# Expert weights loaded in runs of two rows, and a reordered end of the up product, in a two-layer expert and recurrent model on one core

## The edit

Every expert load now gives a partition two neighbouring rows of the matrix, 8 KB that lie together, where it gave one row of 4 KB: row `a * 256 + 2 * p + j` goes to partition `p`, place `2 * a + j`. To match, the stationary columns of the gather and of the fold product are taken at every second column (`paired`), and the gains and shifts of the gathered columns are rearranged once a layer, by eight small products (four for the gain, four for the shift) into one bank and one copy to `PAIRED`. In the second block the transposes of the last hidden tiles (`turn_hidden(5, ...)`) come after the first two part products of place 1 in place of those of place 0; VectorE forms the down sums of place 0 before the part products of the last column group are taken up, and those of places 1 and 2 around the last product of gate and up, ahead of `hidden_sums(5, ...)`.

```diff
--- before.py
+++ after.py
@@ -299,6 +299,11 @@
         AFF = m["aff"].rearrange("p (t e) -> p t e", t=4)
         POS = m["lam_rows"][:, 0:64].rearrange("p (t e) -> p t e", t=4)
         SMALL = m["small"]
+        PAIRED = SMALL[:, 58:90].rearrange("p (j g a s) -> p j g a s", j=2, g=2, s=2)
+
+        def paired(row, k):
+
+            return row.rearrange("p (a n j) -> p a j n", n=P, j=2)[:, k // 2, k % 2, :]
 
         block = ctx.enter_context(nc.Block())
         pe = Count("tensor", nc.tensor)
@@ -578,12 +583,17 @@
             def expert_rows_of(l, q):
 
                 w = A[("exp_w_gate", "exp_w_up", "exp_w_down")[q // 2 % 3]]
-                return w[l, q // 6, (q % 2) * CN:(q % 2 + 1) * CN, :].rearrange("(k p) n -> p k n", p=P)
+                return w[l, q // 6, (q % 2) * CN:(q % 2 + 1) * CN, :]
+
+            def load_rows(to, rows, what):
+
+                eng.dma_start(to.rearrange("p (a j) n -> p a j n", j=2),
+                              rows.rearrange("(a p j) n -> p a j n", p=P, j=2)).then_inc(sem[what], 16)
 
             def expert_load(l, q):
 
                 s = EXPERT_SLOTS[l][ring_turn(l, q) % RING]
-                eng.dma_start(wide[s], expert_rows_of(l, q)).then_inc(sem[f"chunk{s}"], 16)
+                load_rows(wide[s], expert_rows_of(l, q), f"chunk{s}")
 
             def first_expert_loads(l):
 
@@ -601,7 +611,7 @@
                     k = 0
                     for part in extra_parts(x):
                         n = part.shape[1]
-                        eng.dma_start(part, expert_rows_of(l, RING + x)[:, k:k + n, :]).then_inc(sem[f"extra{x}"], 16)
+                        load_rows(part, expert_rows_of(l, RING + x)[k * P:(k + n) * P, :], f"extra{x}")
                         k += n
                     if x == 0:
                         j, q = turns.pop(0)
@@ -1228,6 +1238,14 @@
                     ada_fold(11, DENSE)
                     yield
                     gate_rows(1)
+                    u = bank_for(DENSE)
+                    for j in range(2):
+                        for half in range(2):
+                            for g, cols in enumerate((GAIN[1], SHIFT[1])):
+                                last = mm(U(u)[64 * half:64 * half + 64, 16 * j + 8 * g:16 * j + 8 * g + 8],
+                                          ident.rearrange("p (n j) -> p j n", j=2)[:, j, :],
+                                          cols.rearrange("p (a h) s -> p h a s", h=2)[:, half], start=True, stop=True)
+                    last.then_inc(full[u % BANKS], 1)
                     yield
 
                 def route(s):
@@ -1255,7 +1273,7 @@
                         for j in range(4):
                             k = 4 * i + j
                             for t in range(2):
-                                last = mm(U(u)[:, j * P:(j + 1) * P], XN[:, 2 * s + t, k * P:(k + 1) * P],
+                                last = mm(U(u)[:, j * P:(j + 1) * P], paired(XN[:, 2 * s + t, :], k),
                                           sel(2 * s + t)[:, 0, :], start=(t == 0), stop=(t == 1))
                         last.then_inc(full[u % BANKS], 1)
                         gathered_units.append(u)
@@ -1319,7 +1337,7 @@
                             for j, parts in enumerate((GATE_PARTS, UP_PARTS)):
                                 for i in range(4):
                                     last = mm(U(u)[:, (4 * j + i) * M:(4 * j + i + 1) * M],
-                                              parts[:, c, i * P:(i + 1) * P], FOLD[M], start=True, stop=True)
+                                              paired(parts[:, c, :], i), FOLD[M], start=True, stop=True)
                                     if held[0]:
                                         release(last)
                             last.then_inc(full[u % BANKS], 1)
@@ -1658,7 +1676,7 @@
                     sums = lambda i: (lambda place: down_sum(place, i, FF_TILES[DOWN_ORDER[place]] // 2))
                     down_part("p1", h_tile(0, 1), weights(0, 0), places)
                     down_part("p2", h_tile(1, 1), weights(1, 0), places)
-                    if places[0] == 0:
+                    if places[0] == 1:
                         turn_hidden(5, [0, 1])
                     nc.tensor.wait_ge(sem["w_sums"], pe.due("w_sums", 4 * len(places) - 1))
                     down_part("p7", h_sum(1), weights(0, 1), places)
@@ -1706,7 +1724,7 @@
             e.eng.wait_ge(full[u % BANKS], e.uses(u))
             for j, (k, s) in enumerate(items):
                 o, i = into[:, k, :, 32 * s:32 * s + 32], U(u)[:, j * P:(j + 1) * P].rearrange("p (e c) -> p e c", e=4)
-                g, b = GAIN[1][:, k, s:s + 1], SHIFT[1][:, k, s:s + 1]
+                g, b = (PAIRED[:, k % 2, i_row, k // 2, s:s + 1] for i_row in range(2))
                 if e is ac:
                     ins = nc.scalar.activation(o, i, ACT.Identity, scale=g, bias=b)
                 else:
@@ -1935,6 +1953,8 @@
                     ac.unit(2, lane=DENSE)
                     yield
                     ac.unit(lane=DENSE)
+                    u = ac.unit(lane=DENSE)
+                    nc.scalar.wait_ge(free[u % BANKS], ac.uses(u))
                     yield
 
                 def route(s):
@@ -2221,9 +2241,8 @@
                     nc.scalar.wait_ge(free[u_gate % BANKS], ac.uses(u_gate))
                     row(part[1], part[1], ACT.Silu, "gate_silu")
                 u_first = ac.unit()
-                ac.unit()
+                ac.unit(6)
                 turned_hidden(5, [0, 1])
-                ac.unit(5)
                 row(SS2[:, 62:63], ones[:, 0:1], ACT.Sqrt, "scalar_step")
                 landed(u_first)
                 frees(nc.scalar.copy(PARTS[0][0], U(u_first)[:, :]), u_first)
@@ -2603,6 +2622,8 @@
                     step(v.memset(SMALL[:, 90:91], 0.0), "mod_ready")
                     yield
                     rows_of_gate(1)
+                    u = landed(dv.unit(lane=DENSE))
+                    frees(v.tensor_copy(SMALL[:, 58:90], U(u)[:, 0:32]), u)
                     yield
 
                 def route(s):
@@ -3045,12 +3066,12 @@
                     up_sums(i, 3)
                     if i:
                         hidden_sums(i - 1, turned)
+                    if i == len(FF_WIDTHS) - 1:
+                        down_sums(0)
                     u_p7, u_p5, u_p6, u_p3, u_p4 = [dv.unit() for _ in range(5)]
                     landed(u_p5)
                     if i + 1 < len(FF_WIDTHS):
                         up_sums(i + 1, 0)
-                    else:
-                        down_sums(0)
                     landed(u_p6)
                     frees(tt(part[1], part[1], U(u_p6)[:, 0:n], ALU.add), u_p6)
                     step(tt(part[2], part[1], U(u_p5)[:, 0:n], ALU.add))
@@ -3059,8 +3080,6 @@
                     frees(tt(part[3], part[1], U(u_p5)[:, 0:n], ALU.add), u_p5)
                     if i + 1 < len(FF_WIDTHS):
                         up_sums(i + 1, 1)
-                    else:
-                        down_sums(1)
                     landed(u_p3)
                     frees(tt(part[2], part[2], U(u_p3)[:, 0:n], ALU.add), u_p3)
                     nc.vector.wait_ge(sem["gate_silu"], dv.due("gate_silu"))
@@ -3069,11 +3088,13 @@
                         up_sums(i + 1, 2)
                     landed(u_p4)
                     frees(tt(part[1], part[1], U(u_p4)[:, 0:n], ALU.add), u_p4)
-                u_p1, u_p2, turned, u_p7, u_p5, u_p6, u_p4, u_p3 = [dv.unit() for _ in range(8)]
+                u_p1, u_p2, u_p7, u_p5, u_p6, u_p4, u_p3, turned = [dv.unit() for _ in range(8)]
+                down_sums(1)
                 nc.vector.wait_ge(sem["gate_silu"], dv.due("gate_silu"))
                 step(tt(part[1], part[1], part[3], ALU.mult), "hid_ready")
+                down_sums(2)
                 hidden_sums(5, [turned])
-                for place in range(2, 6):
+                for place in range(3, 6):
                     down_sums(place)
 
                 p1, with_p6, with_p7 = PARTS[0][0], PARTS[0][1], PARTS[0][2]
```

## What the kernel has to compute

```python
def expert_choice_ffn(x, router_w, wg, wu, wd):
    bn, n, _ = x.shape
    cap = CAPACITY_FACTOR * n // N_EXPERTS            # 2 * 256 // 16 = 32
    aff = jax.nn.softmax(jnp.einsum('bnd,de->bne', x, router_w).astype(jnp.float32), axis=-1)
    gate, idx = lax.top_k(aff.transpose(0, 2, 1), cap)
    bidx = jnp.arange(bn)[:, None, None]
    xg = x[bidx, idx]
    hid = jax.nn.silu(jnp.einsum('becd,edf->becf', xg, wg)) * jnp.einsum('becd,edf->becf', xg, wu)
    o = jnp.einsum('becf,efd->becd', hid, wd) * gate[..., None].astype(x.dtype)
    return jnp.zeros_like(x).at[bidx, idx].add(o)

# in each layer of the first block; exp_w_* are (2, 16, 1024, 1024) float32
    x = x + g2 * expert_choice_ffn(rms_norm(x, norm2_g[l]) * (1.0 + sc2) + sh2,
                                   router_w[l], exp_w_gate[l], exp_w_up[l], exp_w_down[l])
```

## Where the time went without the edit

| | |
|---|---|
| time, median of 3 runs (lowest to highest) | 3023.22 us (3022.17 to 3023.78) |
| profiled execution: its time, its span | 3017.21 us, 3015.0 us |
| granted TensorE clock, mean | 0.955 of full speed |
| busy: TensorE products / weight loads | 2769.8 us (92%) / 1542.1 us (51%) |
| busy: VectorE / ScalarE / GpSimd | 1188.0 us (39%) / 590.4 us (20%) / 74.6 us (2%) |
| data moved | 670.21 MB in 231807 packets, mean 222 GB/s |
| queue of SyncE | 653.28 MB in 224848 packets, 57.4% of 16 engines' span |
| chain that ended last | PE 67%, DMA 20%, DVE 6%, SPq 3%, ACT 2%, issue 2% |

### Profiler output for the unedited kernel

The page is one execution under the profiler, slowest core; times in us unless marked ns, Lnnn a source line. Parts: engine busy times, 40 slices in busy tenths (PEclk is TensorE's granted clock), DMA queues, the critical chain, the costliest instruction groups (busy, mean ns, idle before and its releaser), DMA issues.

```text
span 3015.0 us, 31181 instructions
## 1 busy us (share of the span) xinstructions
PE 2769.8 (92%) x12416; PEld 1542.1 (51%) x12416; DVE 1188.0 (39%) x2158; ACT 590.4 (20%) x1159; POOL 74.6 (2%) x125
## 2 busy tenths in 40 slices
PE   6998789999989998987777999999999999999998
PEld 3455554434334555433322586664454686664453
DVE  2545532222325453111111343343665444344674
ACT  1143211111101242101010114240110213330110
POOL 2100000000001000000000000001000000000000
PEclk9999889999999997988898999999999999999999
DMA  9414249999998346999999543224434432314341
GB/s 281 126 57 156 84 177 390 409 409 409 409 409 273 126 147 251 391 409 409 409 409 409 202 140 112 84 84 142 166 140 154 167 140 84 112 61 163 140 181 70
DMA packets 231807, 670.21 MB, mean 222 GB/s; under 512 B 8112, under 2 KB 18664, under 8 KB 231664
## 3 DMA queue, kind: packets, MB, share of 16 engines
q1 hardware_dynamic: 224848, 653.28, 57.4%
q0 software_dynamic: 6816, 14.94, 2.0%
HBM read 667.09 MB, written 2.90 MB: 222 GB/s over the span
## 4 chain that ended last, share of the span: by engine, by line
PE 67%; DMA 20%; DVE 6%; SPq 3%; ACT 2%; issue 2%; POOL 0%; DVEq 0%; ACTq 0%; POOLq 0%
DMA ring<-in_exp_w_up_dram 19%; PE bank L900 18%; PE bank L1585 8%; PE bank L1481 8%; PE bank L912 8%; PE bank L1645 4%; PE bank L1499 4%; PE bank L314 3%; PE bank L1121 3%; SPq L586 2%; PE bank L1173 1%; PE bank L1060 1%; PE bank L1321 1%; PE bank L1082 1%; PE bank L942 1%
## 5 line engine op out<-in xcount | busy, mean ns | idle before, releaser
L912 PE MATMUL bank<-ring,arena 128*64 128x512 f32 (+1 forms) x2992 | 598.1, 639 | 125.1 <-DMA ring<-in_exp_w_up_dram 100.9
L912 PEld LDWEIGHTS bank<-ring,arena 128*64 128x64 f32 (+1 forms) x2992 | 174.2, 129 | 528.9 <-issue 423.7
L900 PE MATMUL bank<-ring,arena 128*128 128x512 f32 (+1 forms) x764 | 318.1, 576 | 1.2 <-ACT arena L442 1.2
L1481 PE MATMUL bank<-ring,arena 128*128 128x512 f32 x640 | 296.0, 593 | 0.0
L1585 PE MATMUL bank<-ring,arena 128*128 128x512 f32 (+1 forms) x672 | 267.1, 557 | 3.8 <-issue 3.3
L900 PEld LDWEIGHTS bank<-ring,arena 128*128 128x128 f32 x764 | 144.5, 191 | 165.3 <-issue 163.2
L900 PE MATMUL bank<-arena,ring 128*128 128x256 f32 x1024 | 222.7, 379 | 0.0
L900 PEld LDWEIGHTS bank<-arena,ring 128*128 128x128 f32 x1024 | 193.5, 189 | 29.0 <-issue 0.9
L2658 DVE COPY arena<-bank 128x512 f32<-128x512 f32 x64 | 44.3, 692 | 404.1 <-PE bank L912 403.1
L1585 PEld LDWEIGHTS bank<-ring,arena 128*128 128x128 f32 x672 | 126.6, 190 | 137.6 <-issue 134.9
L1481 PEld LDWEIGHTS bank<-ring,arena 128*128 128x128 f32 x640 | 111.7, 191 | 91.8 <-issue 91.8
(11 more groups left out here) (341 smaller groups left out, 2807.0 us busy)
## 6 DMA issues: line engine op xcount, KB each, us to landing
ring<-in_exp_w_down_dram SPq DMA_DIRECT2D x64, 2048.0 KB, 20.7
ring<-in_exp_w_up_dram SPq DMA_DIRECT2D x63, 2048.0 KB, 23.8
ring<-in_exp_w_gate_dram SPq DMA_DIRECT2D x60, 2048.0 KB, 23.6
ring<-in_w_in_dram SPq DMA_DIRECT2D x42, 2048.0 KB, 7.7
ring<-in_ada_w_dram SPq DMA_DIRECT2D x24, 2048.0 KB, 11.4
ring<-in_w_ffn_up_dram SPq DMA_DIRECT2D x20, 2048.0 KB, 8.0
ring<-in_w_ffn_down_dram SPq DMA_DIRECT2D x10, 2048.0 KB, 8.1
ring<-in_w_out_dram SPq DMA_DIRECT2D x8, 2048.0 KB, 10.1
```

Of the source, the lines that this page charges most:

```text
L900: last = mm(o, lhs(k), rhs(k), start=start and k == 0, stop=stop and k == kt - 1)
L912: last = mm(U(us[c])[g * rows:(g + 1) * rows, :], lhs(k), rhs(i, c), start=(k < parts), stop=(k >= KT - parts))
L1481: last = mm(U(u)[:, :], T[:, k, t * P:(t + 1) * P], w[:, k, :], start=(k == 0), stop=(k == KT - 1))
```

## Measured

Faster: a run takes 1.5% less time than it did.

| | before | after |
|---|---|---|
| time, median (lowest to highest) | 3023.4 us (3022.17 to 3023.78) | 2980.2 us (2969.13 to 2982.7) |
| after / before, 95% interval | | 0.9851 (0.9826 to 0.9876) |
| profiled execution: its span | 3015.0 us | 2979.7 us |
| granted TensorE clock, mean | 0.955 | 0.954 |

What follows compares the result with a forecast made beforehand. The prediction took transfers to set the pace in both expert stages: 3023.2 us, less 25 for longer runs, less 11.6 for closed TensorE gaps, plus 1 for added work, gives 2988 us, range 2966 to 3014.

Steps and rivals of the forecast that it cites:

- two terms of the sum: Faster transfers in both expert stages, 25 us, and closed TensorE gaps at the end of the up product, 11.6 us.
- That the transfers pace both expert stages: In both expert stages 409 GB/s arrive without a break while TensorE waits for weights, 100.9 us before its products.
- The rate of an 8 KB run, 421 GB/s, from two points: Expert loads: with about 9 ns a run independent of length, 8 KB should take about 311 ns, 421 GB/s.
- What the faster loads are worth: Expert stages: 3% of the 420 to 460 us of full loads in each layer, 25 us for both layers.
- The gap before the last transposes: End of the up product: TensorE idles 5.8 us in each of two layers for VectorE's last product; closing saves 11.6 us.
- The cost of what was added: Eight small products and one copy in each expert layer, at most 1 or 2 us.
- The strongest way to a slower kernel: Every-second-column loads in fold and first-layer gathers cost twice as much, adding 100 us; about 3040 us, slower 0.09.

## Looking back

### Why the prediction was right

The kernel took 2980.2 us where 2988 was forecast; the ratio to the kernel before is 0.9851, 1.49% less (1.24 to 1.74%). The main cause is the length of a run in the expert loads: with the runs cut back to 4 KB and all else of the change kept, the kernel took 3006.5 us and its two expert stages 941 us, and with the same number of transfers but 8 KB runs 2973.5 us and 914 us. The rest is the new order at the end of the up product in the second block, worth 13.6 us (9 to 18) alone. The mechanism was right; in the two profiled executions two terms of the sum were off by 4 us each and in opposite directions, which is luck, and one cost was left out of the sum.

- **That the transfers pace both expert stages** held. Before, 409 GB/s arrived without a break while TensorE waited 125 us before its expert products; with 421 GB/s it waited 97 us, and the first layer, where TensorE had little to wait (its products stood 27 us for the up weights), became 11.4 us shorter. There the transfers no longer pace the whole stage: in the window from 550 to 600 us TensorE was busy throughout. With the expert loads cut to 2 KB runs both stages became longer, 496 and 488 us against 475 and 465 before the change. Over all the profiled executions the two stages took 471 to 479 and 459 to 465 us at 409 GB/s (four kernels) and 463 to 464 and 450 to 455 us at 421 (three kernels), so the two groups don't overlap.
- **The rate of an 8 KB run, 421 GB/s, from two points** held. 2 KB loads at 387 GB/s and 4 KB loads at 409 are 84.7 and 160.2 ns a run and engine; the straight line through them gives 311 ns for 8 KB, and 421 GB/s is 311.3 ns. The Trainium skill, "DMA: Bandwidth & Descriptors", section "Where 436 GB/s comes from", gives 435.2 GB/s as the ceiling of 16 ports of 32 bytes at 850 MHz. By that, the part of a run that grows with its bytes would be 16 ports at full rate, and the trace agrees: 2,048 bytes in 75.5 ns on 16 engines are 434 GB/s. The Trainium skill, "DMA: Bandwidth & Descriptors", section "Why small descriptors are slow (HBM only)", has a fixed overhead of about 3 cycles a packet, beside 32 bytes of descriptor metadata for each operation. The 3 cycles are 3.5 ns at 850 MHz, an estimate from the page; this case's runs show 9 ns in all, and the measurement decides. What takes the 9 ns no run here shows. It is not the issuing by SyncE: before the change 409 GB/s arrived from 600 to 640 us while SyncE was issuing for 30 us and paused for the rest.
- **What the faster loads are worth**, forecast as 25 us, was 21 us in the expert stages of the two profiled executions, and 27 us (21 to 33) with the loads changed alone. TensorE's waits before the expert products fell by 28 us in the two profiled executions; the 7 us between 28 and 21 are taken up under the cost of what was added.
- **The gap before the last transposes**, forecast as 5.8 us in each of two layers and to close, did close. This term was sized too small: 11.6 us were forecast, and the down products became 7.2 and 8.7 us shorter, 15.9 in all. The forecast counted only the idle time. Behind the gap TensorE's granted clock was 0.50 (1.2 GHz) for some microseconds before it was back at 1.00 (2.4 GHz), and single products took up to 1057 ns, against 595 ns at most when the gap was gone; that is the other 4.3 us. The prediction put the closing down to both the later transposes and the earlier sums of VectorE; with the transposes moved alone the kernel gained the same (ratio 0.9951 against 0.9955 with both), with VectorE's product as late as before, 8.9 us behind the first down product, and TensorE asking for it 15.5 us behind.
- **The cost of what was added**, forecast as 1 to 2 us, left out the fold. The eight small products took 1.05 us of TensorE in layer 0. The fold product whose weight load reads every second column went from 276 to 283 ns in the median, 7 us over 1024 of them, and the sum had nothing for it. The waits for transfers can hide it: with these loads and 4 KB runs the kernel was as fast as with the new order alone (ratios 0.996 and 0.9955). In the change the waits fell by 28 us and the stages became only 21 us shorter, the same 7 us; that the fold accounts for it is an inference, for no run has 8 KB runs with the old columns.
- **The strongest way to a slower kernel**, that a weight load which reads every second column would take twice as long, did not come: in the fold the load went from 192 to 198 ns in the median. The mean went from 200 to 212 ns, but it was 217 in a kernel with the old columns and the new order, so the mean doesn't show the cost.

What stays open: the medians differ by 43 us and the two profiled executions by 35, which is what the forecast's terms add up to. The kernel before took 3012 to 3026 us in later runs, so 8 us is within its spread. A part of the gain may lie between the expert stages: from the last expert product of layer 0 to the first of layer 1 the four profiled executions with 4 KB runs took 288.6 to 293.7 us and the three with 8 KB runs 283.7 to 288.4. The cause of that is not shown.

### What to carry to other kernels

Where a profile shows a stage with the transfers full and TensorE waiting, read the rate at two run lengths of the same kernel, turn each into time per run and engine, and draw the line: it gave the rate of a length not yet tried to 1 GB/s, and here the last doubling, from 4 to 8 KB, was still worth 3% of the rate. Rows of a matrix may be dealt to the partitions in any order as long as the other operand's rows follow; taking the stationary operand at every second column cost 6 ns a load and 7 ns a product in the median, which is worth counting. Here an idle time of 5.8 us on TensorE cost slower products behind it too, and it was enough to let TensorE ask later, with work that is ready put in front; the late engine's own order did not have to be touched.

### What the runs showed of the hardware

- Time per run of a transfer from HBM into 128 partitions, with 16 engines full: 84.7, 160.2 and 311.3 ns for 2, 4 and 8 KB, thus 9 ns plus 75.5 ns for each 2 KB.
- Halving the size of the transfers from 2 MB to 1 MB at the same run changed neither the rate (421 GB/s) nor the ratio (0.9852 against 0.9851).
- A gap of 5.8 us on TensorE cost another 1.4 us in one layer and 2.9 us in the other, with a granted clock of 0.50 in the first microseconds behind it.
- Weight loads of 128x128 float32 that read every second column took 198 ns in the median against 192, and the fold products behind them 283 ns against 276.
